# A fused decoder layer on eight cores: gate weights loaded first, stored angles asked for earlier, two pairs of rotation buffers, casting loads tied to output rows

## The chip, the cores and the metric

The kernel runs on the 8 cores of one Trainium2 chip, one batch element on each core, with the same program. The metric is device time in microseconds of the slowest core, the median of several runs. PE is TensorE, DVE is VectorE, ACT is ScalarE, POOL is GpSimd and SP is SyncE.

## The reference, cut to what matters

```
proj = x @ w_in                       # x (8, 2048, 1024), w_in (1024, 5120)
x_m, z_m, q_a, k_a, v_a, z_a, q_c, z_c = split(proj)
x_conv = silu(causal_conv(x_m, w, b)) # 4 taps
q_m, k_m, v_m = blockdiag(x_conv, wq), blockdiag(x_conv, wk), blockdiag(x_m, wv)
gates = concat([q_m, k_m, v_m]) @ w_gates + b_gates
h = mlstm_chunkwise(q_m, k_m, v_m, i, log_sigmoid(f))      # 4 heads of 256
out_m = (norm(h) * g + skip * x_conv) * silu(z_m)
qa, ka = rotary(q_a, positions), rotary(k_a, positions)    # 4 heads of 128
out_a = moba_attention(qa, ka, v_a) * silu(z_a)            # blocks of 256, own + best 3
out_c = softmax(q_c @ k_mem.T * s) @ v_mem * silu(z_c)     # 256 memory tokens
y = layer_norm(2 ** 0.25 * x + concat([out_m, out_a, out_c]) @ w_out)
```

## The kernel before

The 2048 tokens of a core are worked off in four tiles j (or T) of 512. Weights and x lie in memory as f32 and are wanted as bf16; every such load is issued by POOL and casts on the way ("casting load", 1 MB of bf16 each; the first ones are cut in halves). They go through three weight slots `WR` and two slots `X`. All plain transfers (small vectors, rows of x and y, spills) are issued by SP, on a queue of their own.

`make_plan` writes out one list of events. Each engine walks the same list and does its part of each event, so the list is the order of work on every engine; waits are on semaphores. Of the events, `("pj", kind, c, j, s)` is a quarter of a projection tile (two matmuls of 512 columns), `("O", i, half, s)` a quarter of the output projection of the 128 tokens of row block i (16 matmuls for a half), `sc`, `pv` and `on` are scores, values and the normalising of an attention head, `ldw` and `ldx` loads of weights and of x by POOL, `trl` the load of stored angles by SP. `weave` spreads a list of fill events between the main ones.

The run has these stages. First the projections, convolutions and gates of tile 0. Then four rounds of the recurrent group (mLSTM), with the other projections as fill; in the fourth, the keys and values of tiles 2 and 3, and the queries of tiles 0 and 1. From some 340 us on comes the attention of T = 0 to 3, with the output rows of tile T - 1, and queries and gates of later tiles, as fill.

*Gate weights.* `gate_weights` on DVE folds the block-diagonal matrices into the gate matrix (seven instructions), before PE's `gate` of tile 0. Its event `("gw",)` stands between the projections and the convolutions of tile 0. SP issues its load (`WG32`, 384 KB) eighth, after a wait for the second half of the first weights. Five of the seven loads ahead of it are small vectors; the semaphore of the last of them, `skip`, releases ACT's convolutions (L963).

*Angles and rotation.* Cosines and sines of tile j are computed into `TRIGM[j % 2]`, used for the keys, spilled to memory (`d_trs`) and loaded again into `TRIG` (the same bytes as `TRIGM[0]`) for the queries of tile T by `load_trig`. To rotate a head, DVE multiplies the PSUM tile by cosine and sine into `RT1` and `RT2` (L1140 to L1142), and POOL adds the two into the key or query buffer (L1490, `rotate`). There is one pair of buffers, so DVE waits for the add of the head before.

*Output rows.* `output` on DVE (L1349) adds x, which lies in the row buffer `XROW`, to the PSUM bank; `row_scale` ends with L1370, and then SP stores the row (`store_row`). There are two row buffers up to row 13. After the store SP waits for its end and loads row i + 2 into the same buffer. `row_scale` of row i stands in the list behind the second quarter of the first half of row i + 1.

Of the kernel before, what the change touches and what calls it, by code (L numbers as in the profile page):

```python
# [6 lines left out]
F32 = mybir.dt.float32  # L7
# [106 lines left out]
def make_plan():  # L114
# [39 lines left out]
    def gates(j, beside):  # L154

        ev = [(16 * 0.06, ("gate", j, ci)) for ci in range(4)] + [(0, ("gl", j))]
        ev += beside[0] + [(0.2, ("cum", j))] + [(0, ("ze", "zm", 4, 3))] * (j == 3)
        u = 0
        for more in beside[1:]:
            for e in more:  # L160
                ev.append(e)
                if u < 6 and e[0]:
                    ev += unit(4 * j, u)
                    u += 1
        return ev

# [3 lines left out]
    def kv(j, cs):  # L170
        return [e for c in cs for e in tile("k", c, j) + tile("v", c, j)]
# [14 lines left out]
    def quarters(cs, ss):  # L186
        return [(2 * MM, ("pj", "xm", c, 0, s)) for c in cs for s in ss]

    def convs(cs):
        return [(4 * MM, ("conv", c, 0)) for c in cs]  # L190

    first = [(0, ("M",))] + quarters(range(4), (0, 1)) + quarters(range(4), (2, 3))
    first += quarters(range(4, 8), (0, 1)) + [(0, ("gw",))] + convs(range(4))
    first += quarters(range(4, 8), (2, 3)) + convs(range(4, 8))
# [11 lines left out]
        + gates(3, [tile("zm", c, 3) for c in range(4, 8)]),  # L206
        [(0, ("ldm",))] + kv(2, range(4)) + [(0, ("ldx", 4))] + tiles("km", 0) + tile("k", 0, 3) + tile("k", 1, 3) + tile("v", 0, 3) + tile("k", 2, 3) + tile("k", 3, 3)
        + [(0, ("trl", 0))] + tile("v", 1, 3) + tile("v", 2, 3) + tile("v", 3, 3) + [(0, ("ldx", 5))] + tiles("q", 0) + tiles("vm", 0)
        + [(0, ("trl", 1))] + tiles("qc", 0) + [(0, ("ldwo", 1)), (0, ("castwo", 7))]
# [143 lines left out]
def build_nc(counts):  # L353
# [30 lines left out]
    with ExitStack() as es:  # L384
# [48 lines left out]
        RT2 = view(76032, [P, 512], F32)  # L433
        RT2i = view(76032, [P, 512], I32)
        QUARTER = view(205872, [P, 1], F32)
        POS = view(78080, [P, 512], F32)
# [140 lines left out]
        def tanh_slot(kind, c, j):  # L577
            n = Z_TILES.index((kind, c, j))
            return n % 2, Z_TILES[n - 2] if n >= 2 else None

        def row_slot(i):
# [50 lines left out]
        with nc.Block() as block:  # L632
# [282 lines left out]
            def _(act):  # L915
# [131 lines left out]
                def turn_out(g):  # L1047
                    T, hh = divmod(g, 8)
                    w.wait_ge(*bank.is_full(("ot", g)))
                    if T == 0:  # L1050
                        w.wait_ge(*d_trs[3])
                    if T >= 2:
                        w.wait_ge(*bank.is_full(("O", 4 * T - 5, 1)))
                    act.copy(CATHI[T % 2][:, hh + 4 if hh < 4 else hh - 4, :], ps[BANK["ot", g]][:].bitcast(BF16)[:, 0:512]).then_inc(*bank.freed(("ot", g)))
# [48 lines left out]
            def _(dve):  # L1103
                w = Waits(dve)
                rots = []

# [19 lines left out]
                def evacuate(kind, c, j):  # L1126
                    key = (kind, c, j)
                    src = ps[BANK[key]]
                    if kind in ("q", "k"):
# [4 lines left out]
                        else:  # L1134
                            w.wait_ge(*d_trl[j])
                        if rots:
                            w.wait_ge(*rot[rots[-1]])
                        rots.append(key)
                        w.wait_ge(*bank.is_full(key))
                        dve.tensor_tensor(RT1, src[:], COS, ALU.mult)  # L1140
                        dve.tensor_tensor(RT2[0:64, :], src[64:128, :], SIN[0:64, :], ALU.mult)  # L1141
                        dve.tensor_tensor(RT2[64:128, :], src[0:64, :], SIN[64:128, :], ALU.mult).then_inc(*bank.freed(key))  # L1142
                    elif kind in ("xm", "km") and not by_act(kind, c):
# [240 lines left out]
                for c in range(8):  # L1384
                    dve.tensor_tensor(DIAG[:, c, :, :], ident[:].unsqueeze(1).to_broadcast([P, 4, P]), convw[:, c, :].unsqueeze(2).to_broadcast([P, 4, P]), ALU.mult).then_inc(*dw.inc(c))
                expand(2, WVB, "v")
                for ev in PLAN:
                    kind, a = ev[0], ev[1:]
# [8 lines left out]
                    elif kind == "M":  # L1397
                        key_weights()
                    elif kind == "gw":
                        gate_weights()  # L1400
                    elif kind == "gl":
# [39 lines left out]
            def _(pool):  # L1441
# [11 lines left out]
                def load_weights(g):  # L1453
                    kind, part, j = WL[g]
                    if g >= 3:
                        k0, p0, j0 = WL[max(k for k in range(g) if SLOT[k] == SLOT[g])]
                        w.wait_ge(*bank.is_full((k0, 1 if k0 == "vm" else 4 * p0 + 3, j0 if k0 in ("km", "vm") else 2 * j0 + 1)))
                    if (kind, j) == ("zc", 1):
                        w.wait_ge(*bank.is_free(("o", 15, 1)))
                    if kind in ("km", "vm"):  # L1460
                        src = w_kv_d[0 if kind == "km" else 1]
                    else:
                        src = w_in_d[W_GROUP[kind] + part]
                    load(d_w[SLOT[g]], (g,), flat(WR[SLOT[g]]), src)

                def load_x(n):
                    if n >= 2:
                        if n < 6:
                            w.wait_ge(*bank.is_full(("v", 3, n - 2)))
                        else:  # L1470
                            w.wait_ge(*bank.is_full(("za", 3, n - 6)))
                            w.wait_ge(*bank.is_full(("zc", 3, n - 6)))
                        if n == 6:
                            w.wait_ge(*d_wo[3]["w"])
                    load(d_x[n % 2], (n,), flat(X[n % 2]), xT_d[n % 4])

                def rotate(kind, c, j):
# [4 lines left out]
                    else:  # L1482
# [5 lines left out]
                        else:  # L1488
                            w.wait_ge(*bank.is_full(("s", LAST_I[j - 2])))
                    pool.tensor_tensor(dst, RT1, RT2, ALU.add).then_inc(*rot.inc(*key))  # L1490

# [80 lines left out]
            def _(sp):  # L1572
# [14 lines left out]
                def load_trig(T):  # L1587
                    w.wait_ge(*d_trs[3])
                    w.wait_ge(*bank.is_free(("q", 3, T - 1) if T else ("k", 3, 3)))
                    sp.dma_start(out=TRIG, in_=trig_d[T]).then_inc(*d_trl.inc(T))  # L1590
# [34 lines left out]
                sp.dma_start(out=BDC, in_=bd_d).then_inc(*d_bd.inc("bd"))  # L1625
                sp.dma_start(out=convw[:], in_=convw_d).then_inc(*d_cw.inc("cw"))
                small = [(convb, convb_d), (invf, invf_d), (normg, ng_d), (bgrow, bg_d.partition_broadcast(P)), (skipv, sk_d)]
                for n, (dst, src) in enumerate(small):
                    sp.dma_start(out=dst[:], in_=src).then_inc(*(d_small.inc("skip") if n == 4 else d_small.inc(n)))
                w.wait_ge(*d_w0[0][1]["w"])  # L1630
                sp.dma_start(out=WG32, in_=wg_d).then_inc(*d_wg.inc("wg"))
                for ev in PLAN:
# [109 lines left out]
```

## Time and profile before

| | us |
|---|---|
| median of 3 runs | 672.19 |
| lowest and highest run | 671.57 and 701.84 |
| the profiled execution, whole | 669.01 |
| its span on the slowest core (core 5) | 667.5 |
| spans of the eight cores | 657.1 to 667.5 |
| TensorE busy | 626.4 |
| VectorE busy | 419.1 |
| ScalarE busy | 350.3 |
| GpSimd busy | 151.1 |

The profile is one execution, and all rows are of its slowest core unless they say otherwise. Times are microseconds from the start of the span. A busy time is the sum of the spans of an engine's instructions; a wait is put down to the instruction that came last.

### The profile page before, as it was taken

The page shows a single profiled execution, that of the slowest core. Times are in us where ns is not written, and L with a number is a line of the kernel's source. Part 1 is how long each engine was busy: PE and PEld are TensorE (multiplying, and loading weights), DVE is VectorE, ACT ScalarE, POOL GpSimd, SP SyncE. Part 2 cuts the span into 40 slices and gives each one's busy share as a digit, 9 for nine tenths or more (in the row PEclk, how much of TensorE's full clock was granted, in tenths as well). Part 3 has the DMA queues.
Part 4 walks back from the last instruction along what each step waited for, and adds up shares of the span by engine and source line. Part 5 has one row for each costly group of instructions (what it writes and reads, how often), then busy time and mean ns, then how long its engine had stood idle before and what let it go on. Part 6 is the DMA issues. An engine that isn't in the chain of part 4 may idle for free.

```text
span 667.5 us, 14107 instructions; the slowest of 8 cores (657.1 to 667.5 us)
## 1 busy us (share of the span) xinstructions
PE 626.4 (94%) x4416; PEld 348.4 (52%) x4416; DVE 419.1 (63%) x972; ACT 350.3 (52%) x670; POOL 151.1 (23%) x201
## 2 busy tenths in 40 slices
PE   4999999999999999988998997999999999999995
PEld 2455556555555565643544554454455555555542
DVE  5036557897668567977677575767443647343476
ACT  0466448375769775632466753341666455566400
POOL 8001113374225423664245000023000000000000
PEclk9999999999899999998999999899999999999999
DMA  8943527239965456579945897314301223111322
GB/s 113 184 66 64 111 42 134 41 70 186 164 95 98 127 92 100 80 126 204 192 96 150 259 194 180 103 64 95 64 1 64 98 94 127 65 64 65 127 95 95
DMA packets 15912, 73.25 MB, mean 110 GB/s; under 512 B 2528, under 2 KB 2656, under 8 KB 10848
## 3 DMA queue, kind: packets, MB, share of 16 engines
q0 software_dynamic: 6048, 36.18, 33.7%
q1 hardware_dynamic: 9792, 36.16, 16.4%
q8 instruction: 39, 0.64, 0.4%
q14 instruction: 33, 0.27, 0.2%
HBM read 93.83 MB, written 18.87 MB: 169 GB/s over the span
## 4 chain that ended last, share of the span: by engine, by line
PE 75%; DVE 8%; DMA 8%; issue 4%; ACT 3%; POOL 1%; DVEq 0%; ACTq 0%; SPq 0%; POOLq 0%
PE ps L670 24%; PE ps L875 15%; PE ps L664 8%; PE ps L828 5%; PE ps L792 4%; PE ps L681 3%; PE ps L794 2%; DMA arena<-w_in 2%; DMA arena<-wg 2%; PE ps L746 2%; PE ps L758 2%; DMA y<-arena 2%; DVE arena L1141 1%; DMA arena<-trig_s 1%; DVE arena L1142 1%
## 5 line engine op out<-in xcount | busy, mean ns | idle before, releaser
L670 PE MATMUL ps<-arena 128*128 128x512 bf16 x896 | 233.8, 383 | 4.1 <-DMA arena<-w_in 4.1
L1045 ACT ACTIVATE arena<-ps 128x512 bf16<-128x512 f32 (+1 forms) x176 | 101.1, 580 | 96.6 <-PE ps L794 36.4
L875 PE MATMUL ps<-arena 128*128 128x512 bf16 x512 | 127.1, 383 | 0.0
L670 PEld LDWEIGHTS ps<-arena 128*128 128x128 bf16 x896 | 82.5, 99 | 61.2 <-issue 8.4
L664 PE MATMUL ps<-arena 128*128 128x512 bf16 x384 | 102.9, 379 | 1.0 <-DVE arena L1233 1.0
L875 PEld LDWEIGHTS ps<-arena 128*128 128x128 bf16 x512 | 48.4, 99 | 47.7 <-issue 1.6
L1490 POOL TENSOR_TENSOR arena<-arena 128x512 bf16<-128x512 f32 x32 | 40.6, 1268 | 134.4 <-DVE arena L1142 134.3
L828 PEld LDWEIGHTS ps<-arena 128*128 128x128 bf16 x672 | 51.2, 98 | 34.7 <-issue 2.3
L828 PE MATMUL ps<-arena 128*128 128x129 bf16 x672 | 66.7, 220 | 0.8 <-ACT arena L1045 0.8
L1243 DVE SCALAR_TENSOR_TENSOR arena<-arena,ps 128x257 f32<-128x257 f32 x120 | 52.4, 479 | 22.3 <-PE ps L746 22.0
L1349 DVE SCALAR_TENSOR_TENSOR arena<-arena,ps 128x512 f32<-128x512 f32 x32 | 21.9, 685 | 54.9 <-PE ps L875 49.6
L1496 POOL CAST arena<-arena 128x514 bf16<-128x514 f32 x60 | 37.0, 617 | 85.1 <-PE ps L758 72.0
L1001 ACT CAST arena<-ps 128x512 bf16<-128x512 f32 x64 | 37.1, 590 | 35.1 <-PE ps L724 26.0
L792 PE MATMUL ps<-arena 128*128 128x512 bf16 (+1 forms) x128 | 48.1, 376 | 6.9 <-DVE arena L1349 4.2
L955 ACT CAST arena<-ps 128x512 bf16<-128x512 f32 (+1 forms) x60 | 34.6, 581 | 30.7 <-PE ps L670 24.1
L664 PEld LDWEIGHTS ps<-arena 128*128 128x128 bf16 x384 | 34.0, 98 | 25.7 <-issue 1.1
L1162 DVE SCALAR_TENSOR_TENSOR arena<-arena,ps 128x512 bf16<-128x512 f32 x32 | 21.8, 687 | 36.8 <-ACT arena L934 36.8
L1503 POOL TENSOR_TENSOR arena<-arena 128x512 bf16<-128x512 f32 x32 | 37.1, 1181 | 18.2 <-DVE arena L1291 18.2
L1017 ACT COPY arena<-ps 128x257 f32<-128x257 f32 x64 | 23.9, 373 | 29.3 <-PE ps L758 18.7
L1320 DVE SCALAR_TENSOR_TENSOR arena<-ps,arena 128x128 bf16<-128x128 f32 x128 | 36.0, 344 | 1.2
L1140 DVE TENSOR_TENSOR arena<-ps,arena 128x512 f32<-128x512 f32 x32 | 22.1, 689 | 21.4 <-PE ps L670 13.8
L1037 ACT ACTIVATE arena<-arena 128x256 bf16<-128x256 f32 x60 | 31.1, 593 | 5.6 <-DVE arena L1275 3.8
(153 smaller groups left out, 905.4 us busy)
## 6 DMA issues: line engine op xcount, KB each, us to landing
arena<-w_in POOLq DMA_DIRECT2D x18, 1024.0 KB, 12.2
arena<-x SPq DMA_DIRECT2D x16, 512.0 KB, 3.6
arena<-xT POOLq DMA_DIRECT2D x7, 1024.0 KB, 22.5
y<-arena SPq DMA_DIRECT2D x14, 512.0 KB, 2.7
wob_s<-w_out POOLq DMA_DIRECT2D x8, 512.0 KB, 9.9
catm_s<-arena SPq DMA_DIRECT2D x4, 1024.0 KB, 14.9
arena<-wob_s SPq DMA_DIRECT2D x4, 1024.0 KB, 10.5
arena<-catm_s SPq DMA_DIRECT2D x4, 1024.0 KB, 6.6
```

Of the source, the lines that this page charges most:

```text
L664: mm = pe.matmul(ps[b][:], X[j % 2][:, kc, sl128[c]], WR[sl][:, kc, :], start=kc == 0, stop=kc == 7)
L670: mm = pe.matmul(ps[b][:], WR[sl][:, kc, cs], X[xslot(kind, j)[1]][:, kc, :], start=kc == 0, stop=kc == 7)
L792: mm = pe.matmul(ps[b][:, lo:512], KA[:, h, sl128[kc]], qa[:, h, lo:512], start=True, stop=not (selw or own))
L828: mm = pe.matmul(ps[b][:, o:o + 129], E[:, idx % 4, lo + k * P:lo + (k + 1) * P], v, start=quarter % 2 == 0 and (idx, kc) == first, stop=q ...
L875: mm = pe.matmul(ps[b][:], src, WO[:, kc, half * 512:(half + 1) * 512], start=kc == 0, stop=kc == 11)
L1001: act.copy(dst, src).then_inc(*bank.freed(("U", i, u)))
L1045: act.activation(out=E[:, idx % 4, lo:hi], in_=ps[BANK["s", idx]][:, lo:hi], func=AF.Exp, scale=SC128).then_inc(*bank.freed(("s", idx)))
L1243: dve.scalar_tensor_tensor(C32[:, h, dc, 0:257], C32[:, h, dc, 0:257], WX[i // 4 % 2][:, 48 + n:49 + n], ps[BANK["D", i, h, dc]][:, 0:257] ...
L1320: stt = dve.scalar_tensor_tensor(ON[:, g % 2, sl128[quarter]], views[b][:, quarter % 2, 0:128], RD[:, g % 2, quarter:quarter + 1], Z[T][:, ...
L1490: pool.tensor_tensor(dst, RT1, RT2, ALU.add).then_inc(*rot.inc(*key))
L1496: pool.tensor_copy(CBF[:, h, :, 0:257], C32[:, h, :, 0:257]).then_inc(*cbf.inc(i, h))
L1503: pool.tensor_tensor(CATM[j % 2][:, c, :], TG[:, ec, :], CATM[j % 2][:, c, :], ALU.mult).then_inc(*outm.inc(j, h, ec))
```

## The change

Five things are done. (1) The load of the gate weights is issued third on SP, without a wait, and DVE computes the gate weights before it walks the list. (2) The load of the angles of query tile 0 stands earlier in the list, and waits for the spill of tile 2 and for the bank of the fourth head of key tile 2, instead of those of tile 3. (3) Queries of tiles 0 and 1 alternate between two pairs of rotation buffers; the second pair lies where `TRIGM[1]` and later the half of the attention's output are, hence the added waits. (4) The casting loads of the queries' and cross queries' weights for tiles 2 and 3 wait for output rows 0 and 1, and the load of x for tile 3 waits for row 2. A load of x waits for the fourth key head beside the fourth value chunk. (5) `gates` appends the units that its fill had no room for.

```
@@ gates
-        return ev
+        return ev + [x for k in range(u, 6) for x in unit(4 * j, k)]
@@ list
-    first += quarters(range(4, 8), (0, 1)) + [(0, ("gw",))] + convs(range(4))
+    first += quarters(range(4, 8), (0, 1)) + convs(range(4))
-        ... + [(0, ("ldx", 4))] + tiles("km", 0) + ... + tile("k", 3, 3) + [(0, ("trl", 0))] + tile("v", 1, 3) ...
+        ... + [(0, ("ldx", 4)), (0, ("trl", 0))] + tiles("km", 0) + ... + tile("k", 3, 3) + tile("v", 1, 3) ...
@@ buffers
+        RT = [(RT1, RT2), (view(164272, [P, 512], F32), view(166320, [P, 512], F32))]
+        def rot_pair(kind, c, j):
+            return c % 2 if kind == "q" and j < 2 else 0
@@ scalar, turn_out, T == 0
+                        w.wait_ge(*rot["q", 3, 1])
@@ vector, evacuate of q and k
-                        if rots:
-                            w.wait_ge(*rot[rots[-1]])
-                        rots.append(key)
+                        n = rot_pair(*key)
+                        a, b = RT[n]
+                        if rots[n]:
+                            w.wait_ge(*rot[rots[n][-1]])
+                        elif n:
+                            w.wait_ge(*d_trs[3])
+                            w.wait_ge(*bank.is_free(("k", 3, 3)))
+                        rots[n].append(key)
@@ vector, start
+                gate_weights()
                 for ev in PLAN:
-                    elif kind == "gw":
-                        gate_weights()
@@ gpsimd, load_weights
+                    if (kind, j) in (("q", 1), ("qc", 1)):
+                        w.wait_ge(*bank.is_full(("O", int(kind == "qc"), 1)))
@@ gpsimd, load_x
                             w.wait_ge(*bank.is_full(("v", 3, n - 2)))
+                            w.wait_ge(*bank.is_full(("k", 3, n - 2)))
...
+                        elif n == 7:
+                            w.wait_ge(*bank.is_full(("O", 2, 1)))
@@ sync, load_trig
-                    w.wait_ge(*d_trs[3])
-                    w.wait_ge(*bank.is_free(("q", 3, T - 1) if T else ("k", 3, 3)))
+                    w.wait_ge(*d_trs[3 if T else 2])
+                    w.wait_ge(*bank.is_free(("q", 3, T - 1) if T else ("k", 3, 2)))
@@ sync, start
                 sp.dma_start(out=convw[:], in_=convw_d).then_inc(*d_cw.inc("cw"))
+                sp.dma_start(out=WG32, in_=wg_d).then_inc(*d_wg.inc("wg"))
                 (the five small vectors)
-                w.wait_ge(*d_w0[0][1]["w"])
-                sp.dma_start(out=WG32, in_=wg_d).then_inc(*d_wg.inc("wg"))
```

`weave` hands out zero-cost events without shifting the others, so the order of all other events is the same as before.

## Rows read from the trace of the kernel before

**Rows 1.** The page: the span, and TensorE's busy time, share and instructions.
```profile
span 667.5 us, 14107 instructions; the slowest of 8 cores (657.1 to 667.5 us)
...
PE 626.4 (94%) x4416; PEld 348.4 (52%) x4416; DVE 419.1 (63%) x972; ACT 350.3 (52%) x670; POOL 151.1 (23%) x201
```
**Rows 2.** Timeline of the start: start, duration, engine, line, operation, count, idle before it.
```profile
19.91 7.07 PE L670 MATMUL ps<-arena 128*128 128x512 bf16 x32 [1.34 <-DMA arena<-w_in]
...
27.99 1.50 ACT L963 ACTIVATE arena<-ps,convb_s 128x512 bf16<-128x512 f32 x2 [4.11 <-PE ps L681]
...
32.99 1.09 DVE L1177 TENSOR_TENSOR arena<-arena 128x256 f32<-128x256 f32 x3 [8.68 <-DMA arena<-wg]
...
36.77 1.02 PE L681 MATMUL ps<-arena 128*128 128x512 bf16 x4 [0.27 <-DVE arena L1148]
```
**Rows 3.** DMA issues: line, count, size, microseconds from issue to landing.
```profile
skip_s<-skip SPq DMA_DIRECT2D x1, 4.0 KB, 18.6
```
**Rows 4.** Packets, MB, share of 16 engines: 9 to 10 us, then 25 to 26.
```profile
q0 software_dynamic: 42, 0.17, 110.3%
q1 hardware_dynamic: 42, 0.00, 5.8%
...
q1 hardware_dynamic: 28, 0.09, 35.6%
```
**Rows 5.** Chain of waits in order of time: start, duration, what.
```profile
291.04 6.88 DMA arena<-trig_s
...
401.61 11.08 DMA y<-arena
412.75 4.20 DMA arena<-x
```
**Rows 6.** Timeline of VectorE, 276 to 372 us.
```profile
298.14 0.69 DVE L1140 TENSOR_TENSOR arena<-ps,arena 128x512 f32<-128x512 f32 x1 [3.75 <-DMA arena<-trig_s]
...
306.63 0.69 DVE L1140 TENSOR_TENSOR arena<-ps,arena 128x512 f32<-128x512 f32 x1 [1.20 <-POOL arena L1490]
```
**Rows 7.** Timeline of TensorE, 276 to 324 us.
```profile
294.31 1.46 PE L670 MATMUL ps<-arena 128*128 128x512 bf16 x6
...
300.38 0.27 PE L754 MATMUL ps<-arena 128*128 128x257 bf16 x1 [1.25 <-DVE arena L1142]
...
310.08 0.76 PE L746 MATMUL ps<-arena 128*128 128x257 bf16 x2 [0.62 <-DVE arena L1243]
...
311.92 1.91 PE L668 MATMUL ps<-arena 128*128 128x512 bf16 x4
```
**Rows 8.** Timelines of VectorE and TensorE, 376 to 470 us.
```profile
406.51 0.69 DVE L1349 SCALAR_TENSOR_TENSOR arena<-arena,ps 128x512 f32<-128x512 f32 x1 [1.09 <-PE ps L875]
...
410.61 1.28 DVE L1370 SCALAR_TENSOR_TENSOR arena<-arena 128x1024 f32<-128x1024 f32 x1 [0.18 <-DVE arena L1365]
417.12 0.69 DVE L1349 SCALAR_TENSOR_TENSOR arena<-arena,ps 128x512 f32<-128x512 f32 x1 [5.22 <-DMA arena<-x]
...
428.05 0.69 DVE L1349 SCALAR_TENSOR_TENSOR arena<-arena,ps 128x512 f32<-128x512 f32 x1 [0.17 <-PE ps L875]
...
417.95 0.58 PE L792 MATMUL ps<-arena 128*128 128x512 bf16 x1 [4.22 <-DVE arena L1349]
418.33 1.91 PE L875 MATMUL ps<-arena 128*128 128x512 bf16 x4
...
431.35 0.39 PE L828 MATMUL ps<-arena 128*128 128x129 bf16 x4
```
**Rows 9.** Timeline of GpSimd: the last of the four casting loads.
```profile
385.23 0.54 POOL L1448 DMA_DIRECT2D arena<-xT  x1
```
**Rows 10.** Packets, MB, share: 406 to 408 us (plain queue), 458 to 460 us (casting).
```profile
q1 hardware_dynamic: 35, 0.14, 18.8%
...
q0 software_dynamic: 49, 0.40, 95.7%
```
**Rows 11.** Waits of VectorE on core 4: total, times, longest.
```profile
DVE arena L1349 <- DMA arena<-x: 0.2, 1, 0.2
```

More of the change, by code:

```diff
@@ L206, in make_plan @@
         + gates(3, [tile("zm", c, 3) for c in range(4, 8)]),
-        [(0, ("ldm",))] + kv(2, range(4)) + [(0, ("ldx", 4))] + tiles("km", 0) + tile("k", 0, 3) + tile("k", 1, 3) + tile("v", 0, 3) + tile("k", 2, 3) + tile("k", 3, 3)
-        + [(0, ("trl", 0))] + tile("v", 1, 3) + tile("v", 2, 3) + tile("v", 3, 3) + [(0, ("ldx", 5))] + tiles("q", 0) + tiles("vm", 0)
+        [(0, ("ldm",))] + kv(2, range(4)) + [(0, ("ldx", 4)), (0, ("trl", 0))] + tiles("km", 0) + tile("k", 0, 3) + tile("k", 1, 3) + tile("v", 0, 3) + tile("k", 2, 3) + tile("k", 3, 3)
+        + tile("v", 1, 3) + tile("v", 2, 3) + tile("v", 3, 3) + [(0, ("ldx", 5))] + tiles("q", 0) + tiles("vm", 0)
         + [(0, ("trl", 1))] + tiles("qc", 0) + [(0, ("ldwo", 1)), (0, ("castwo", 7))]
@@ L1104, in _ @@
                 w = Waits(dve)
-                rots = []
+                rots = [[], []]
                 def angles(j, part):
@@ L1135, in evacuate @@
                             w.wait_ge(*d_trl[j])
-                        if rots:
-                            w.wait_ge(*rot[rots[-1]])
-                        rots.append(key)
+                        n = rot_pair(*key)
[6 more added lines that the diff above has]
+                        rots[n].append(key)
                         w.wait_ge(*bank.is_full(key))
-                        dve.tensor_tensor(RT1, src[:], COS, ALU.mult)
-                        dve.tensor_tensor(RT2[0:64, :], src[64:128, :], SIN[0:64, :], ALU.mult)
-                        dve.tensor_tensor(RT2[64:128, :], src[0:64, :], SIN[64:128, :], ALU.mult).then_inc(*bank.freed(key))
+                        dve.tensor_tensor(a, src[:], COS, ALU.mult)
+                        dve.tensor_tensor(b[0:64, :], src[64:128, :], SIN[0:64, :], ALU.mult)
+                        dve.tensor_tensor(b[64:128, :], src[0:64, :], SIN[64:128, :], ALU.mult).then_inc(*bank.freed(key))
                     elif kind in ("xm", "km") and not by_act(kind, c):
@@ L1489, in rotate @@
                             w.wait_ge(*bank.is_full(("s", LAST_I[j - 2])))
-                    pool.tensor_tensor(dst, RT1, RT2, ALU.add).then_inc(*rot.inc(*key))
+                    a, b = RT[rot_pair(*key)]
+                    pool.tensor_tensor(dst, a, b, ALU.add).then_inc(*rot.inc(*key))
                 def m_copy(i, h):
```

## The prediction

> **What bounds the kernel now.** The page comes first: TensorE (PE) is busy for 626.4 of the 667.5 us of the span [rows 1], so a change can only shorten the 41 us in which PE idles, the stretches in which it runs at the lower of its two clock levels, or the transfers that cause either. Then the chain of waits in order of time: outside the start it leaves PE for long at two places, a load of the stored angles at 291 us, and a store of an output row followed by the load of another from 401 us on [rows 5]. The timelines of VectorE (DVE) and PE around these two and around the start give their prices. The profiled execution took 669.01 us, its span and 1.5 us around it; the median of the runs is 672.19, 3.2 higher. I sum against 669.0 and add the difference to the median. About 2% (13.4 us) is what a measurement of this kernel can tell from no change.
>
> **Part 1, gate weights at the beginning.** Their load (384 KB) leaves SP third instead of behind the second half of the first weights. In its old place DVE stood 8.68 us for it, and the evacuation behind it made PE wait 0.27 us before a convolution [rows 2]. That 0.3 us goes. In its new place the load runs while the first casting loads saturate the DMA engines: in the microsecond from 9 to 10 42 packets of them and 42 of the plain queue were moved, one for one [rows 4]. Two costs follow. First, PE's second start, at 19.91 us, is released by such a casting load with 1.34 us of idle before it [rows 2], so what the 384 KB take from the engines moves PE's whole later work. Lower bound: the plain queue moved 0.14 MB with 18.8% of 2 us [rows 10], so 0.38 MB take 1.0 us. Upper bound: where this very load ran before, 0.09 MB took 35.6% of 1 us [rows 4], so 1.5 us. I take 1.4, as the partners are again casting loads of weights and x. Second, five small loads queue behind it; the last of them, the skip vector, needed 18.6 us from 4.5, so landed at 23.1 [rows 3], and ScalarE's first convolution waits for it. 128 more packets at 42 per us are 3.0 us: 26.1, with the 1.4 above 27.5; the convolution starts at 27.99 [rows 2] and would start at 29.4. So it is covered by 1.9 us; without that cover each microsecond costs one. On DVE the gate weights (2.9 us) now stand ahead of the copies of the key matrices, which free two PSUM banks that PE asks for only in the second half of its work from 19.91 us; covered. Net **+1.1 us** (0.7 to 1.2; more if the skip vector is late, below).
>
> **Part 2, angles earlier and a second buffer pair.** The load of the first angles waits now for the fourth head of the third key tile instead of the fourth tile's, some 20 us earlier (about 271 us), and on SP nothing lies between. DVE waited 3.75 us for it before the first query rotation at 298.14 [rows 6]; the query tile's last matmuls begin at 294.31 and end by 295.7 [rows 7]. So 2.5 us go, and the 1.20 us that DVE waited for GpSimd before the third rotation at 306.63 [rows 6] go with the second pair; the waits for GpSimd in the later query tiles stay, since those use one pair. PE lost five idle spells between 300.38 and 310.08, 1.25, 0.51, 0.59, 1.08 and 0.62 us, 4.05 together, and ran at the lower clock after them: four matmuls in 1.91 us [rows 7] instead of 1.02 [rows 2], some 1.9 us in all until 314. Redone with DVE earlier by 2.5 + 1.2 = 3.7 us, PE would be 4.05 ahead there, so about 0.5 to 1 of idle stays, and what is late next is DVE's state update ahead of the state matmuls, as DVE has 10.6 us of work in these 12. I take 3.6 of idle plus 1.9 of clock, less 0.5 for the second load of the angles, which comes with the queries by as much earlier but still meets the same casting loads: **-5.0 us**. Bounds: -3.0 if the clock falls all the same or that load is late by 2 us, -6.0 if no idle is left. The added waits (the spill of the fourth angles, the fourth key tile's bank, on ScalarE the rotation of the fourth query head) were all over tens of microseconds before; nothing.
>
> **Part 3, casting loads spread over the output rows.** Today four casting loads of 1 MB each are issued within 5 us, the last at 385.23 [rows 9]; at 0.40 MB in 2 us [rows 10] they take over 20 us, and more with other transfers beside them. The store of row 0, issued at 401.61, took 11.08 us, and the load of row 2 into its buffer, which waits for it, 4.20 [rows 5]. DVE waited 5.22 us at row 2's first half, PE 4.22 us behind it, then four matmuls took 1.91 us [rows 8]: with the smaller matmuls beside them 2.35 us of lower clock, so 6.6 us in all. Afterwards the load for the cross queries waits for row 1 to be finished by PE, at about 406.4 (DVE takes it at 406.51 [rows 8]), and as it stands ahead in GpSimd's queue, the one for the queries goes with it; the third waits for row 2, about 416. Row 0's store at 401.6 then finds the engines free, and row 2's stall of 6.6 us goes. But row 1's store is ready when its last scaling ends, 410.61 + 1.28 = 411.9 [rows 8], in the middle of them: a casting load moves 0.40 MB in 2 us [rows 10], so two of them last from 407.6 to 420.2 and the third to about 428 with the store's share. In such a stretch the plain queue got 35 packets in 2 us [rows 10]. A store has 128 (4 KB each): with some 3 us before its first, as row 0's had, 10 to 11 us, and like row 0's it ends at 423. Then the load of row 3 starts: packets one for one until 428, then alone, landed at 428.5 to 431, I take 429.7. Row 3's first half is complete today at 427.93 and would be at 427.93 - 4.22 - 2.35 = 421.4. PE can go on for 3.4 us, to the values at 431.35 that take this bank [rows 8]: to 424.8. With 0.8 us for DVE it starts at 430.5: idle 5.7, and again 2.35 of lower clock, 8.0 in all, against 6.6. **+1.4 us.** Nearest rows for the bounds: landing at 426 (a load without competition, 4.2 us, begun a little earlier) gives 2.0 of idle and maybe no clock loss, -4.6; landing at 432 gives +3.8. The stall hits cores that are spared today, such as core 4, where DVE waited 0.2 us for that row [rows 11]; but they end up to 10 us sooner [rows 1], so core 5 or its like still sets the end. The queries' weights land by 422 and are wanted at 434 or later; the third load too. The units added at the end of the gate lists are none, as every list is used up already, and the extra wait for the fourth key head ahead of a load of x is over when the values' one is.
>
> **Sum.** 1.1 - 5.0 + 1.4 = -2.5: 666.5 in the profiled execution's terms, **669.7** as a median.
>
> A rule of the Trainium skill speaks another way about part 3. The profile shows row 0's store at 11.08 us with casting loads beside it, and 4.20 for the load after them [rows 5]. The Trainium skill, DMA: Bandwidth & Descriptors, section Anatomy of one DMA, fits a transfer by itself with about 2.0 us and its bytes at 436 GB/s: 3.2 us for 512 KB, an estimate by that page. By that row 1's store and row 3's load would be through before 419, and the first rival below would be the outcome; the rows say that this holds only off the casting loads.
>
> **Rivals.** (a) *The rows come clear.* If the plain queue is served faster than in row 0's case, by 421.4 + 3.4 - 0.8 = 424 for row 3, there is no stall: -6.6 instead of +1.4, sum -10.5, so 661.7. For it: on core 4 the store got through with 0.2 us of wait [rows 11], as the casting loads were nearly done there. Against: here they are just begun. Chance 0.2.
> (b) *Slower: both transfers in contention.* The load of row 3 comes as late as the store did, 11 us: 423.2 + 11 = 434.2. PE idles 10.2, and with the clock 12.5 us against 6.6: +5.9, sum +2.0, 674.2. It decides from a landing at 432.1 on (8.1 of idle, +3.9). For it: the third casting load follows the two at once. Against: it is done by 428, and 4.2 us was the time without it. Chance 0.17.
> (c) *The skip vector is late.* If the small loads fall behind the large packets that come after the halves, ScalarE starts its convolutions at 33 instead of 29.4 and PE waits for banks: +3.6, sum +1.1, 673.3. Against: they have 1.9 us to spare. Chance 0.08.
> (d) *The angles were not it.* DVE stays the bound from 295 to 310, and the earlier start is lost in the second angles' wait: -1.5 instead of -5.0, sum +1.0, 673.2. Chance 0.1.
>
> **How the numbers follow.** The forecast has 0.45, its own range by the bounds above 662 to 674. The range over all is 661 to 676: (a) lies at its lower edge, (b) to (d) within. Faster by over 2% (under 658.7) needs (a) with every other bound on its good side: 0.04. Slower by over 2% (over 685.6) has no mechanism here beyond a mishap: 0.03. Same 0.93.
>
> **What would show it.** In the changed profile: the gate weights' load landed by about 9 us, PE's second start at 21.3, and ScalarE's first convolution released by PE and not by a transfer; no wait of DVE for the stored angles near 295 and full clock from 300 to 320; row 0's store in under 4 us, row 1's in 10 to 11, and DVE waiting about 8 us for row 3 with PE at half clock behind it. The prediction is wrong if row 1's store takes under 6 us, if row 3's load takes over 10, or if ScalarE waits for the skip vector.

## The result and the profile after

The changed kernel takes **675.09 us** (median of 4 runs, 674.82 to 676.48) against 672.21 for the kernel before on the same chip: ratio 1.005, 95% interval 1.003 to 1.007. Medians in us, here and below, are over all executions, ratios over those alone in which no die was slowed to a lower granted clock (such as the 701.84 us one of before), so where the two differ the ratio is the one to go by. That is 2.9 us slower where 2.5 us faster was forecast: inside the range, and less than 2%, but on the wrong side. The profiled execution took 676.48 us, 7.5 more than the one of before; that one had been 3.2 below its median.

The page of the profile, against [rows 1]: 7.4 us more span at 6.9 us less busy time of PE (whose records here lack some matmuls), and a new entry among the costliest idle times: PE waiting for VectorE to add x to an output row (L1359).
```profile
span 674.9 us, 14033 instructions; the slowest of 8 cores (667.1 to 674.9 us)
...
PE 619.5 (92%) x4336; PEld 348.0 (52%) x4416; DVE 418.8 (62%) x972; ACT 349.9 (52%) x670; POOL 152.1 (23%) x201
...
L832 PE MATMUL ps<-arena 128*128 128x129 bf16 x672 | 66.9, 221 | 11.1 <-DVE arena L1359 10.2
```
The fastest core now takes what only the slowest took before: 667.1 to 674.9 us against 657.1 to 667.5 [rows 1]. The median core lost 10 us, the slowest 7.4.

To see where, each core's span is cut at five PE instructions: the first gate matmul, the first matmul with km's weights, the first with vm's, the first with the output projection's weights, and the first that scores the next queries against the block means, which follows row 3. km and vm are the keys and values of the memory tokens. In the table: the mean over the 8 cores and in brackets the lowest and highest. A core without a stall takes 61.4 us for the rows' stage, and the stages left out are the same on every core of both kernels (230.7 to 231.1 us from gates to km, 213.8 to 213.9 after the rows; over all kernels below, single cores reach 233.0 and 215.0).

| kernel | start of gates | km to vm | vm to rows | stage of the rows |
|---|---|---|---|---|
| before | 39.1 (38.6-40.1) | 34.1 (32.9-35.3) | 79.8 (79.0-81.2) | 63.4 (61.4-68.3) |
| changed | 40.9 (39.2-42.1) | 32.9 (32.8-32.9) | 78.8 (77.8-81.4) | 73.2 (71.7-74.8) |

**The start.** The timeline of the slowest core, 6, answers to [rows 2]. The gate weights are worked on at 13.0, PE starts again at 23.05 (19.91 on core 5 before), and ScalarE's first convolution is released by PE, not by a transfer.
```profile
13.01 1.09 DVE L1187 TENSOR_TENSOR arena<-arena 128x256 f32<-128x256 f32 x3
...
23.05 7.07 PE L674 MATMUL ps<-arena 128*128 128x512 bf16 x31 [3.33 <-DMA arena<-w_in]
...
31.13 1.50 ACT L967 ACTIVATE arena<-ps,convb_s 128x512 bf16<-128x512 f32 x2 [4.11 <-PE ps L685]
```
The DMA issues of the first 40 us, against [rows 3]. The gate weights, issued at 1.96, landed at 10.9, not at the 9 that the prediction gave as a sign. The skip vector, issued at 4.48, landed at 28.8, 2.3 us ahead of that convolution; on the other cores 0.4 to 2.3 us ahead.
```profile
arena<-wg SPq DMA_DIRECT2D x1, 384.0 KB, 8.9
...
skip_s<-skip SPq DMA_DIRECT2D x1, 4.0 KB, 24.3
```
**The angles.** VectorE's timeline, against [rows 6]: the first query rotation waits for PE alone, and neither there nor at the third rotation does a wait for the angles or for GpSimd remain.
```profile
298.19 0.69 DVE L1150 TENSOR_TENSOR arena<-ps,arena 128x512 f32<-128x512 f32 x1 [1.48 <-PE ps L674]
```
PE's timeline, against [rows 7]: of the five idle spells three short ones are left (0.42, 0.57, 0.22), and a new one of 2.61 us follows, with a stretch at the lower clock behind it: six matmuls take 2.43 us, and 1.46 a little later. So the full clock that the prediction wanted to see from 300 to 320 did not hold.
```profile
305.24 0.27 PE L740 MATMUL ps<-arena 128*128 128x128 bf16 x2 [0.42 <-DVE arena L1152]
...
308.83 0.66 PE L750 MATMUL ps<-arena 128*128 128x257 bf16 x2 [0.57 <-DVE arena L1253]
...
314.22 0.81 PE L674 MATMUL ps<-arena 128*128 128x512 bf16 x3 [2.61 <-DMA arena<-w_in]
...
316.45 2.43 PE L674 MATMUL ps<-arena 128*128 128x512 bf16 x6
...
321.33 1.46 PE L674 MATMUL ps<-arena 128*128 128x512 bf16 x6
```
**The rows.** The chain of waits, against [rows 5]. The stored angles are gone from it; the cross-query weights (the casting load for which PE waited at 314.22) are in it, and the long store is now row 1's, with row 3's load behind it. The last line, of the DMA issues, is row 0's store.
```profile
298.16 15.61 DMA arena<-w_in
...
413.72 15.09 DMA y<-arena
428.87 6.60 DMA arena<-x
...
y<-arena SPq DMA_DIRECT2D x1, 512.0 KB, 2.6
```
Timelines of VectorE and PE, against [rows 8]. VectorE waits 12.84 us for row 3. PE idles 10.23 us and then runs two matmuls in the time of four.
```profile
412.36 1.28 DVE L1380 SCALAR_TENSOR_TENSOR arena<-arena 128x1024 f32<-128x1024 f32 x1 [0.18 <-DVE arena L1375]
...
435.64 0.69 DVE L1359 SCALAR_TENSOR_TENSOR arena<-arena,ps 128x512 f32<-128x512 f32 x1 [12.84 <-DMA arena<-x]
...
436.58 0.59 PE L832 MATMUL ps<-arena 128*128 128x129 bf16 x4 [10.23 <-DVE arena L1359]
...
437.81 1.06 PE L879 MATMUL ps<-arena 128*128 128x512 bf16 x2 [0.22 <-issue]
```
What the DMA queues moved in single stretches of 2 us, against [rows 10]; q0 carries the casting loads, q1 the store. The blocks are 414 to 416, 416 to 418, 418 to 420 and 424 to 426 us. The store was issued at 413.72 and moved nothing until 418; from 420 on it went almost packet for packet with the casting loads (in the blocks shown, 34 packets beside 29).
```profile
q0 software_dynamic: 38, 0.31, 103.1%
...
q0 software_dynamic: 30, 0.23, 98.7%
...
q0 software_dynamic: 41, 0.25, 90.0%
q1 hardware_dynamic: 22, 0.09, 11.6%
...
q0 software_dynamic: 29, 0.23, 74.5%
q1 hardware_dynamic: 34, 0.14, 17.8%
```
The three late casting loads on this core, with KB and the median time to landing. The cross queries' was issued at 408.7 and took 11.8 us, the queries' at 409.2 and took 20.0, x's at 418.2.
```profile
arena<-w_in POOLq DMA_DIRECT2D x2, 1024.0 KB, 15.9
arena<-xT POOLq DMA_DIRECT2D x1, 1024.0 KB, 16.3
```

### The profile page after: what moved, and what is told of

Read it like the earlier page. It is cut to its first block, busy times and chain, and to the rows that moved or that the text cites. A ratio compares the mean times of both kernels' runs of the same rounds, so it can differ in the third digit from the quotient of the medians.

```text
span 674.9 us, 14033 instructions; the slowest of 8 cores (667.1 to 674.9 us)
## 1 busy us (share of the span) xinstructions
PE 619.5 (92%) x4336; PEld 348.0 (52%) x4416; DVE 418.8 (62%) x972; ACT 349.9 (52%) x670; POOL 152.1 (23%) x201
## 4 chain that ended last, share of the span: by engine, by line
PE 74%; DMA 8%; DVE 8%; issue 5%; ACT 3%; POOL 1%; DVEq 0%; ACTq 0%; POOLq 0%; SPq 0%
PE ps L674 25%; PE ps L879 13%; PE ps L668 8%; DMA arena<-w_in 5%; PE ps L832 5%; PE ps L685 4%; PE ps L796 3%; PE ps L798 3%; DMA y<-arena 2%; PE ps L762 2%; PE ps L750 2%; DMA arena<-x 1%; PE ps L844 1%; PE ps L740 1%; PE ps L728 1%
## 5 line engine op out<-in xcount | busy, mean ns | idle before, releaser
L674 PE MATMUL ps<-arena 128*128 128x512 bf16 x863 | 228.6, 384 | 11.4 <-DMA arena<-w_in 9.7
L879 PE MATMUL ps<-arena 128*128 128x512 bf16 x493 | 123.0, 381 | 1.1 <-issue 0.4
L668 PE MATMUL ps<-arena 128*128 128x512 bf16 x368 | 99.8, 379 | 2.1 <-DVE arena L1243 1.2
L832 PE MATMUL ps<-arena 128*128 128x129 bf16 x672 | 66.9, 221 | 11.1 <-DVE arena L1359 10.2
L1253 DVE SCALAR_TENSOR_TENSOR arena<-arena,ps 128x257 f32<-128x257 f32 x120 | 52.5, 480 | 23.8 <-PE ps L750 23.1
L1359 DVE SCALAR_TENSOR_TENSOR arena<-arena,ps 128x512 f32<-128x512 f32 x32 | 21.9, 685 | 59.9 <-PE ps L879 47.0
L796 PE MATMUL ps<-arena 128*128 128x512 bf16 (+1 forms) x121 | 45.3, 374 | 2.7 <-DVE arena L1330 2.7
L668 PEld LDWEIGHTS ps<-arena 128*128 128x128 bf16 x384 | 34.1, 98 | 25.7 <-issue 1.1
L1172 DVE SCALAR_TENSOR_TENSOR arena<-arena,ps 128x512 bf16<-128x512 f32 x32 | 21.8, 686 | 35.1 <-ACT arena L938 35.1
L1243 DVE SCALAR_TENSOR_TENSOR arena<-ps,arena,triT 128x128 bf16<-128x128 f32 x64 | 22.2, 348 | 19.9 <-PE ps L740 19.7
## 6 DMA issues: line engine op xcount, KB each, us to landing
wob_s<-w_out POOLq DMA_DIRECT2D x8, 512.0 KB, 10.5
catm_s<-arena SPq DMA_DIRECT2D x4, 1024.0 KB, 15.4
```

Source lines behind the costliest of these rows:

```text
L668: mm = pe.matmul(ps[b][:], X[j % 2][:, kc, sl128[c]], WR[sl][:, kc, :], start=kc == 0, stop=kc == 7)
L674: mm = pe.matmul(ps[b][:], WR[sl][:, kc, cs], X[xslot(kind, j)[1]][:, kc, :], start=kc == 0, stop=kc == 7)
L796: mm = pe.matmul(ps[b][:, lo:512], KA[:, h, sl128[kc]], qa[:, h, lo:512], start=True, stop=not (selw or own))
L832: mm = pe.matmul(ps[b][:, o:o + 129], E[:, idx % 4, lo + k * P:lo + (k + 1) * P], v, start=quarter % 2 == 0 and (idx, kc) == first, stop=q ...
L879: mm = pe.matmul(ps[b][:], src, WO[:, kc, half * 512:(half + 1) * 512], start=kc == 0, stop=kc == 11)
L1253: dve.scalar_tensor_tensor(C32[:, h, dc, 0:257], C32[:, h, dc, 0:257], WX[i // 4 % 2][:, 48 + n:49 + n], ps[BANK["D", i, h, dc]][:, 0:257] ...
```

## The experiments

Three sets of four, each set on one chip with the kernel before beside it (medians of before 669.4, 669.5 and 669.9 us there). Ratios are to the kernel before, with their 95% intervals; no effect here reaches 2%, so each is judged by its interval. All but the changed kernel again, the casting loads in quarters and the one held query load leave out the two additions that never act (the units behind the gate lists, the key head's wait).

### The parts one by one

**Part 2 alone** (angles earlier and the second pair).
```diff
-        + [(0, ("trl", 0))] + tile("v", 1, 3) + ...
+        [(0, ("ldm",))] + kv(2, range(4)) + [(0, ("ldx", 4)), (0, ("trl", 0))] + ...
+                        a, b = RT[rot_pair(*key)]
```


> The kernel before with the angles asked for earlier and the second pair of rotation buffers, nothing else. Theory (the three parts add, and the loss sits in the start and in the output rows): 4 to 5 us faster than before, some 668, with no wait of VectorE for the stored angles near 295 us. Rival (what this part gives is taken back at the next wait, the cross queries' weights, for which TensorE waited 2.6 us in the changed kernel): at most 1 us faster.

Measured: 666.25 us, 0.9958 (0.9944 to 0.9973), so -2.8 us. That is less than the 4 to 5 us of the theory and more than the rival's 1. The first angles' wait is gone on all cores, km to vm takes 32.8 to 33.1. PE waits 0.5 to 2.4 us for the cross-query weights instead.

**Part 3 alone** (the casting loads).
```diff
+                    if (kind, j) in (("q", 1), ("qc", 1)):
+                        w.wait_ge(*bank.is_full(("O", int(kind == "qc"), 1)))
...
+                        elif n == 7:
+                            w.wait_ge(*bank.is_full(("O", 2, 1)))
```


> The kernel before with the casting loads tied to output rows 0 to 2, nothing else. Theory (the store of row 1 goes out in the middle of the casting loads, packet for packet, and row 3's load waits for it): 4 to 7 us slower than before, some 677, every core waiting 10 us or more for row 3 and none for row 2. Rival (the row stall is only long in the changed kernel because the parts ahead of it shift it): within 2 us of before.

Measured: 677.60 us, 1.0124 (1.0106 to 1.0142), +8.3 us, more than the 4 to 7 expected. All cores stall: the rows' stage takes 72.1 to 73.8 us, row 1's store 11.8 to 15.4. The chain of its slowest core:
```profile
413.52 13.61 DMA y<-arena
427.19 7.50 DMA arena<-x
```
**Part 1 alone** (gate weights first).
```diff
                 expand(2, WVB, "v")
+                gate_weights()
...
+                sp.dma_start(out=WG32, in_=wg_d).then_inc(*d_wg.inc("wg"))
                 small = [(convb, convb_d), ...
```


> The kernel before with the gate weights loaded and folded at the beginning, nothing else. Theory (the early load takes DMA time from the first casting loads and nothing else): the gate matmuls of tile 0 start 0.6 to 3.1 us later than before by core, and the whole is 1 to 3 us slower, some 674. Rival (the small vectors behind it hold up the convolutions): ScalarE shows a wait for a transfer ahead of its first convolution, and the whole is over 3 us slower.

Measured: 671.25 us, 1.0027 (1.0014 to 1.0041), +1.8 us. No wait of ScalarE for the skip vector, which landed 0.5 to 2.0 us ahead of the first convolution. The gates' start scatters by 1 us from core to core, so one trace says little on it; over all profiled executions of this study (56 cores with part 1, 56 without) it is at 40.8 with and at 39.9 without: +0.9 us, by standard deviations of 0.9 and 1.0 certain to 0.2 if the cores of one execution count as independent.

**Part 2, and of part 3 only the last load of x**, held until row 3's first half.
```diff
+                        elif n == 7:
+                            w.wait_ge(*bank.is_full(("O", 3, 0)))
```


> The kernel before with the earlier angles and the second buffer pair, and of the loads only that of x for the last tile held back, until the first half of output row 3 is complete; the queries' weights load at once as before. Theory (the casting loads then end before row 0's store and begin again only when row 3 is in place): no core waits over 1 us for a row, 8 to 10 us faster than before, some 663. Rival (a stall moves on whatever is held back): row 0's or row 1's store still takes over 8 us, and the whole is no faster than with the angles and the pair alone.

Measured: 663.21 us, 0.9893 (0.9871 to 0.9915), -7.2 us, the lowest ratio of the study. The rows' stage takes 61.4 us on all eight cores: no wait for any row of x. So of the four casting loads that row 0's store met before, taking away the last one is enough. Whether taking away another one of the four would do as well, no run shows.

### The whole change with one part undone

**Without part 3.** The edit: both waits of part 3 taken out of the changed kernel.

> Parts 1 and 2, the casting loads as in the kernel before. Theory (the parts act at three separate places, and the slowest core's stall at the rows is the one core 5 had before): the single ratios 0.9958 and 1.0027 add up to 0.9985, and the stage of the rows takes 61.4 to 68 us as before. The whole change gave 1.005, so part 3 costs 0.65% in company, 4.4 us, and not the 1.24% it cost alone. Rival (parts 1 and 2 disturb each other or part 3's cost is the same 1.24% everywhere): 0.9926, or over 1.001.

Measured: 668.48 us, 0.9979 (0.9960 to 0.9999), rows' stage 61.4 to 68.7. The single ratios add up to 0.9985: the theory.

**Without part 1.** The edit: the gate weights' load and work back in their old places.

> Parts 2 and 3, the gate weights as in the kernel before. If part 1 costs in company what it cost alone (0.27%): 1.0023, with the gates' first matmul some 2 to 3 us earlier than in the changed kernel on every core and nothing else moved. If the single ratios of parts 2 and 3 simply add: 1.0082. The stage of the rows takes 72 to 74 us on all cores by both.

Measured: 673.93 us, 1.0076 (1.0052 to 1.0100); the sum of parts 2 and 3 alone is 1.0082, so it is the adding up that came true, not the 1.0023. The gates start at 39.9 on average, 1.0 us earlier than in the changed kernel; 2 to 3 were expected by both.

**The changed kernel again**, unaltered.

> The changed kernel itself once more, beside the kernel before and the experiments. Theory (the single parts add up, and the ratio 1.005 of the first comparison was low because the kernel before has stalls of chance length at the rows, 61.4 to 68 us by core, that another series of executions meets differently): 0.9958 + 0.0124 + 0.0027, so 1.011, 676 to 677 us, all cores with 72 to 74 us at the rows. Rival (in company the parts cost less): 1.005 again, 673 us.

Measured: 674.51 us, 1.0065 (1.0043 to 1.0088); rows' stage 71.7 to 74.1. The first comparison's 1.005 stands, and the forecast 1.011 is out: all three parts together cost some 0.4% less than one by one, of which the intervals leave 0.1% certain. That was a miss of the additive theory. Against the kernel without part 3, part 3 costs 0.86% (0.56 to 1.16), 5.8 us, where alone it cost 8.3; part 1 costs nothing that can be told against the kernel without it (1.0065 and 1.0076). Why the sum falls short is open. The stall itself is hardly shorter in company: on the mean core part 3 adds 9.5 us to the rows' stage alone (63.4 to 72.9) and 8.8 to 9.3 in company (64.0 to 72.7 and 73.2). So the slowest core is where to look, though that is argued and not shown: a stall that hits one or two cores hard and a stall that hits all are both read at the last core, and before, this core changes from execution to execution.

### Which load, and by what mechanism

**The changed kernel with the query weights' loads where they were**; only the last load of x is held, until row 2 as in the change.
```diff
-                    if (kind, j) in (("q", 1), ("qc", 1)):
-                        w.wait_ge(*bank.is_full(("O", int(kind == "qc"), 1)))
```


> The changed kernel, but the two loads of query weights go where they went before; only the last load of x is held, until row 2 as in the change. Theory (the harm of part 3 is that the two query loads are put on top of row 1's store): row 1's store back at 3 to 6 us, the stage of the rows 61.4 to 63 us on all cores, ratio 0.992 (0.9893 of the run with only x held until row 3, plus 0.27% of the gate weights). Rival (the load of x at 418 us by itself, in the middle of row 2's store and row 4's load, costs as well): stage 65 to 68 us, ratio 0.998 or more.

Measured: 662.45 us, 0.9904 (0.9879 to 0.9929): two lines less turn 0.5% to 0.65% of loss into 1% of gain. The rows' stage is 61.4 us on all cores. SP's timeline on the slowest core: row 0's store and row 2's load, row 1's store and row 3's load, each pair 2.7 to 3.2 us apart; row 2's store, which meets the load of x issued at 417.1, takes 6.5, and VectorE does not wait for that.
```profile
402.26 0.34 SPq L1632 DMA_DIRECT2D y<-arena  x1
405.48 0.33 SPq L1588 DMA_DIRECT2D arena<-x  x1
412.63 0.34 SPq L1632 DMA_DIRECT2D y<-arena  x1
415.35 0.33 SPq L1588 DMA_DIRECT2D arena<-x  x1
421.80 0.34 SPq L1632 DMA_DIRECT2D y<-arena  x1
428.34 0.33 SPq L1588 DMA_DIRECT2D arena<-x  x1
```
**One query load held instead of two**: the cross queries' goes early, the queries' waits for row 1.
```diff
-                    if (kind, j) in (("q", 1), ("qc", 1)):
-                        w.wait_ge(*bank.is_full(("O", int(kind == "qc"), 1)))
+                    if (kind, j) == ("q", 1):
+                        w.wait_ge(*bank.is_full(("O", 1, 1)))
```


> The changed kernel, but only the load of the query weights (the second of the two) waits, until PE has finished row 1; the one of the cross-query weights goes where it went before. So row 1's store, issued at 412 to 414, has 1 MB of casting load beside it in place of 2 MB. Theory (the stall is the length of the casting loads that lie on the store and on row 3's load): the store 9 to 11 us instead of 12 to 16, done at about 422, row 3's load partly beside the load of x, the stage of the rows 65 to 68 us against 72 to 74 and 61.4 without a stall; ratio 0.999 to 1.003. Rival (one load at that place is as bad as two, as the store waits until casting loads pause): stage 71 to 74. Other rival (the load of x alone closes the gap): 61.4 to 62.

Measured: 669.87 us, 1.0007 (0.9993 to 1.0020). Rows' stage 65.0 to 69.3 us, so half the stall. Row 1's store takes 5.0 to 7.0 us, less than the 9 to 11 expected, and the load of row 3 more (8.9 to 10.7), since now it is the load that meets a casting load, the one of x. The chain of core 6:
```profile
415.18 6.19 DMA y<-arena
421.43 9.72 DMA arena<-x
```
**The three late casting loads in quarters**: four DMAs of 1024 columns each, the same bytes at the same places.
```diff
+                    for k in range(n):       # n = 4, m = 1024
+                        pool.dma_start(out=dst[:, m * k:m * k + m], in_=src[:, m * k:m * k + m]).then_inc(...)
```


> The changed kernel; each of the three late casting loads is issued as four DMAs of 1024 columns, so its packets have a quarter of the bytes; the same bytes at the same places. Theory (beside casting loads the engines take packet for packet, whatever a packet's size): row 1's store gets through its 128 packets with far fewer of the neighbour's bytes, about 8 us instead of 15, row 3's load 4 to 5 instead of 6.6, VectorE's wait for row 3 4 us instead of 12.8, the stage of the rows 65 to 67 us instead of 72 to 74, ratio about 0.996. Rival (the store waits for whole casting loads that are ahead of it, or gets a share of bytes): the store stays at 13 to 15, the stage at 72 to 74, ratio 1.005.

Measured: 673.39 us, 1.0053 (1.0030 to 1.0077), rows' stage 69.0 to 72.8. The chain of core 1, and its two queues in two blocks, 414 to 416 and 424 to 426:
```profile
409.17 8.52 DMA y<-arena
417.75 9.78 DMA arena<-x
```
```profile
q0 software_dynamic: 113, 0.22, 58.0%
q1 hardware_dynamic: 92, 0.38, 49.3%
...
q0 software_dynamic: 100, 0.18, 53.1%
q1 hardware_dynamic: 91, 0.35, 49.2%
```
Packet for packet is shown: the casting packets have a quarter of the bytes, and the store gets 92 packets to 113 in 2 us where it got 34 to 29. It takes 7.7 to 10.0 us instead of 12.0 to 15.9. The turn by turn begins with its first packet only, though, and that wait did not get shorter: from 409 to 413, 356 small casting packets went and none of the store, as 68 whole ones did from 414 to 418 in the changed kernel. What a plain transfer waits for ahead of its first packet is thus not one packet of the neighbour; what it is stays open. The stall went down by only 2.7 us on average: this wait stayed, and row 3's load now takes 9.8 us against 6.6. That it meets the casting bytes that the store used to meet is an argument; no run separates it. The store's expected time came true, the time of the whole did not.

### Part 2 split

**The earlier angles alone.** The edit: part 2 without the second pair.

> The kernel before with only the earlier load of the first angles. Theory: it removes VectorE's wait for them (3.75 us on core 5 before), and the stage between the two key-matrix products, 32.9 to 35.3 us before, becomes 32.9 to 33.5 on all cores; of the 0.42% of the whole part 2 it gives 0.3%, ratio 0.997. Rival (GpSimd's sums are what paces the query rotations, the wait for the angles only hid it): stage 34 to 35, ratio 1.000.

Measured: 668.13 us, 0.9962 (0.9944 to 0.9979), nearly all of the 0.9958 of the whole part 2; km to vm 32.8 to 33.1 on all cores. The wait for GpSimd (1.20 us) is still there on each core.

**The second pair alone.**

> The kernel before with only the second pair of rotation buffers. Theory: VectorE still waits for the angles and has 1.2 us less wait at the third rotation; PE gains under 1 us on the cores that stalled, stage 32.9 to 34.5, ratio 0.999 (within the interval of no change). Rival (the pair is the part that works): 32.9 on all cores, ratio 0.996.

Measured: 668.35 us, 0.9980 (0.9962 to 0.9998); km to vm 33.0 to 36.0, the wait for the angles up to 4.6 us. So what km to vm loses is the angles' doing. What the pair does is seen by who waits for the cross-query weights: no core of the kernel with the angles alone, all eight with the pair alone, by 0.8 to 3.4 us. PE's timeline on core 6 of the latter:
```profile
304.53 0.27 PE L758 MATMUL ps<-arena 128*128 128x257 bf16 x1 [2.14 <-DVE arena L1152]
...
319.09 1.49 PE L674 MATMUL ps<-arena 128*128 128x512 bf16 x3 [3.38 <-DMA arena<-w_in]
```
GpSimd's sums show the other end of it: from the second rotation's to the third's 3.7 us with one pair, 2.4 with two, and to the fourth's 0.4 less again. With 1.7 us won, PE comes to the cross-query weights before they have landed. On the cores with the longest wait the load was late as well: it took 19.4 us on core 6, against 13.7 to 15.4 in the kernel with the angles alone. How much of the wait is this, no run separates. Whether the pair alone is faster at all is not settled: its km to rows time (mean 114.2 us) is that of the kernels without part 2 (114.3), and the interval of its ratio all but touches 1. On top of the earlier angles it gives 1 us in that stage (113.1 with the angles alone, 112.1 with both), and nothing that the ratios can tell.

## Why the prediction was wrong, step by step

**The failed step is part 3's price**, +1.4 us by "with some 3 us before its first, as row 0's had, 10 to 11 us" for row 1's store. It measured +8.3 alone and +5.8 in company. Place and mechanism were the predicted ones: row 0's store in 2.6 us, row 2's stall gone, row 1's store behind two casting loads, VectorE waiting for row 3, lower clock after it. Three terms were too small, and the sum followed. None of the three things that the prediction named as proof against it came (a store under 6 us, a load over 10, a wait for the skip vector), so it had no sign for this miss.
- The wait for the first packet: from 413.72 to 418, so over 4 us, not 3. It could have been read nearer before: row 0's store, issued at 401.61, had moved nothing until 405, and 10 packets by 406, so it had waited 3.4 us or more.
- The rate: 118 packets in the 8 us from 418 to 426, 30 in 2 us, not 35, as the casting loads do not thin out here; of row 0's packets 74 went in the 2 us from 408 to 410, when its neighbours were ending. The store ended at 428.8 on a core 2 us late; over the cores it took 12.0 to 15.9 us, 1 to 5 more than the 10 to 11 predicted.
- The casting loads' own price, which fixes how long both go on: at 0.40 MB in 2 us [rows 10] two were to end at 420.2 (their 2.1 MB are 10.5 us at that rate, from 407.6 to 418.1; the prediction took 12.6) and the third at 428. They ended at 429.2 and 434.5, on a core 1 to 2 us late, and moved 0.23 to 0.31 MB in a block of 2 us, also in the two blocks in which the store moved nothing. Why they are slower here than at 458 is open.
- The sum of idle and clock follows: 10.2 idle and 2.5 of clock (74.1 in the stage less 61.4 and 10.2), 12.7 against the predicted 5.7 and 2.35, 8.0 in all. The load behind the store was right (6.6 us against 6.7).

Rival (b), "both transfers in contention", named the outcome: 12.5 us of stall, +5.9 for the part, where 12.7 and +5.8 (in company; +8.3 alone) were measured, and it had been given 0.17. Its reason was half right: both transfers were in contention to the end, but the load did not take 11 us but 6.6, and the store carried the excess. Rival (a) is excluded for the change, but it is what happens when the two query loads stay early. What the prediction wrote for it was misread: the 0.2 us of core 4 [rows 11] is a wait at 634 us, for another row; at row 2 VectorE did not wait on core 4 at all.
```profile
634.14 0.69 DVE L1349 SCALAR_TENSOR_TENSOR arena<-arena,ps 128x512 f32<-128x512 f32 x1 [0.25 <-DMA arena<-x]
```
The rule of the Trainium skill, DMA: Bandwidth & Descriptors, section Anatomy of one DMA (3.2 us for 512 KB, an estimate by a fit that the page gives for DMAs issued by GpSimd), was set against the rows; the runs show 2.6 to 2.8 us for a store of SP with free engines and 12.0 to 15.9 beside two casting loads, so the estimate comes near off the casting loads and not beside them, as the prediction had it.

**Part 3's other half was overlooked.** The prediction treated the four casting loads as one block. The single edit that holds only the last, x's, removes the stall at the rows on all cores, with the two query loads left where they were. Held, it was these two that cost.

**Part 2**, -5.0 predicted, -2.8 (-3.7 to -1.8) measured, just under its weak bound of -3.0. Waits of 3.75 and 1.20 us on VectorE went as predicted, and km to rows fell by 2.5 us on average (114.3 without part 2, 111.8 with it). The missing half was called "what is late next" and looked for on VectorE; it was a transfer. The cross-query weights' casting load, issued at 298.16 and landed 15.6 us later, did not come earlier with the rest: PE waited for it 0.5 to 2.6 us on every core of the changed kernel and on none of the kernel before, and got its lower clock there after all. Rival (d), with -1.5, had put the loss elsewhere, on VectorE's wait for the second angles; that wait grew from 1.2 us on the mean core to 1.7, which is the 0.5 that the prediction had taken off.

**Part 1**, +1.1 (0.7 to 1.2) predicted: +0.9 in the stage of 112 cores, +1.8 (0.9 to 2.7) in the time. The skip vector landed at 28.8, predicted 27.5, and was covered, with 2.3 us to spare, since the convolution moved too; on core 2 by 0.4 us only, so the predicted cover of 1.9 was a matter of the core. PE's second start on core 6 was 23.05 against 21.3; over the eight cores it was 20.1 to 23.1. Rival (c) did not come: the first convolution is released by PE on every core.

**The slowest core.** In the kernel before, the stall at the rows reached 6.9 us on one core and was absent on three. The prediction subtracted core 5's 6.6, as if the core that stalls at the rows were always the last one. But a stall of 10 to 13 us on all cores comes on top of the core that is latest for other reasons, too, and the mean core lost 9.8 us in this stage.

## What to carry to other kernels

Moving a large casting load out of the way of one small transfer means asking which small transfer it meets next, and how long the chain of store, buffer and load has until its consumer: here PE came to a stop 12.6 us after row 1's store was issued, and the chain took 21.8 to the landing of row 3. A plain transfer in a stretch that casting loads fill is priced as the wait for its first packet (3.6 to 4.5 us for row 1's store) plus its packets at one for one, and the casting loads by their rate in that stretch, and a wait taken off an engine is worth no more than the arrival of the next weights permits. Try the held loads one by one: here holding one of three, that of x, gives the gain (0.989 to 0.990), and holding the other two the loss.

## What was not expected of the hardware

- The DMA engines alternate by packets and not by bytes once a transfer has begun: 92 to 113 with casting packets of a quarter of the bytes, 34 to 29 with whole ones. Cutting the casting loads raised the plain queue from 0.14 to 0.38 MB in 2 us.
- In such a stretch a plain transfer moved nothing for over 4 us after its issue (68 casting packets from 414 to 418, no other), while with the engines free the whole 512 KB took 2.6 us. Casting packets of a quarter of the bytes left this wait as it was.
